# One row instead of sixty-four for the last norm's weight, and the last two weight units in four pieces

## What was changed

`g_fin` comes in as one row of 2048 numbers (8 KB) into the first partition of the same tile. POOL writes a row of 64 ones into a place in SBUF that is free by then. In blocks 12 to 15 of `up`, after the second unit, a new step `gain` makes PE multiply the 64 ones by 512 numbers of the row (a 1 x 64 by 1 x 512 float32 matmul), which puts them into 64 rows of a turning bank, and ACT copies that bank over `g_fin`. The multiplications by `g_fin` wait for that copy. Beside this, the unit before END is treated as END is.

```diff
     for i in range(4, D_FF // WIDE):
         for part in range(PARTS["up"]):
             unit("up", i, part)
+            if part == 1 and i >= D_FF // WIDE - 4:
+                do(("gain", i - (D_FF // WIDE - 4)))
...
+PIECED = END - 1
...
-    given("g_fin", (OWN, D))
+    given("g_fin", (1, D))
+    ones = at("ones", 34, [1, OWN])
...
-            if n < END:
+            if n < PIECED:
-                    sp.dma_start(raw[slot][:, c], dram["w_" + kind][i, part, :, c]).then_inc(piece_in[j], 16)
+                    sp.dma_start(raw[slot][:, c], dram["w_" + kind][i, part, :, c]).then_inc(piece_in[4 * (n - PIECED) + j], 16)
-                sp.dma_start(g_fin[:], dram["g_fin"]).then_inc(gfin_in, 16)
+                sp.dma_start(g_fin[0:1, :], dram["g_fin"]).then_inc(gfin_in, 16)
...
+        pool.wait_ge(unit_done, LAST_UNIT["ba", 3] + 1)
+        pool.memset(ones[:], 1.0).then_inc(ones_ok, 1)
...
-            if n == END:
+            if n >= PIECED:
+        def gain(q):
+            b, use = PLACE["gain", q]
+            A.copy(g_fin[:, WIDE * q:WIDE * q + WIDE], turned(act, ("gain", q))[0:OWN, :]).then_inc(drained[b], 1)
...
-                dve.wait_ge(gfin_in, 16)
+                b, use = PLACE["gain", i]
+                dve.wait_ge(drained[b], use + 1)
...
+        def gain(q):
+            pe.wait_ge(gfin_in, 16)
+            pe.wait_ge(ones_ok, 1)
+            dst = free(("gain", q))
+            T.matmul(dst[0:OWN, :], ones[:], g_fin[0:1, WIDE * q:WIDE * q + WIDE], start=True, stop=True).then_inc(turn_done, 1)
```

More of the change, by code:

```diff
@@ L265, in place_banks @@
                 take("all", F_BANKS, (kind, i)) if kind in ("ik", "rx", "v") else take("own", T_BANKS, (kind, i))
-        elif st[0] in ("turn", "index_sum", "turn_u2", "mlp_dup"):
+        elif st[0] in ("turn", "index_sum", "turn_u2", "mlp_dup", "gain"):
             take("turn", turning, st)
@@ L360, in build @@
     sem = nc.alloc_semaphore
-    const_in, mask_in, dist_in, gfin_in, h_in, out_st = (sem(n) for n in (
-        "const_in", "mask_in", "dist_in", "gfin_in", "h_in", "out_st"))
+    const_in, mask_in, dist_in, gfin_in, ones_ok, h_in, out_st = (sem(n) for n in (
+        "const_in", "mask_in", "dist_in", "gfin_in", "ones_ok", "h_in", "out_st"))
     x_in = [sem(f"x_in{t}") for t in range(TT)]
     raw_in = [sem(f"raw_in{r}") for r in range(len(RAW_PLACES))]
-    piece_in = [sem(f"piece_in{j}") for j in range(len(PIECES))]
+    piece_in = [sem(f"piece_in{j}") for j in range(2 * len(PIECES))]
     piece_hi, piece_lo = sem("piece_hi"), sem("piece_lo")
@@ L483, in hi @@
             slot, use, _before = RAW_PLACE[n]
-            if n == END:
+            if n >= PIECED:
                 place_free(act, n, HI_PLACE)
                 for j, c in enumerate(PIECES):
-                    act.wait_ge(piece_in[j], 16)
+                    act.wait_ge(piece_in[4 * (n - PIECED) + j], 16)
                     A.copy(w_hi[HI_PLACE[n][0]][:, c], raw[slot][:, c]).then_inc(piece_hi, 1)
@@ L713, in _ @@
                 "k_out": k_out, "expo": expo, "pt_out": pt_out, "pu_out": pu_out, "yb_out": yb_out,
-                "mlp_root": mlp_root, "use_u2": use_u2, "finish": finish}
+                "mlp_root": mlp_root, "use_u2": use_u2, "gain": gain, "finish": finish}
         converted = 2
@@ L731, in lo @@
             slot, w = RAW_PLACE[n][0], width(n)
-            if n == END:
+            if n >= PIECED:
                 for j, c in enumerate(PIECES):
-                    dve.wait_ge(piece_hi, j + 1)
+                    dve.wait_ge(piece_hi, 4 * (n - PIECED) + j + 1)
                     V.tensor_tensor(w_lo[slot][:, c], raw[slot][:, c], w_hi[HI_PLACE[n][0]][:, c].bitcast(F32),
@@ L1010, in finish @@
             c = slice(WIDE * 3, D)
+            b, use = PLACE["gain", 3]
+            dve.wait_ge(drained[b], use + 1)
             V.scalar_tensor_tensor(out=h[0:OWN, c], in0=h[0:OWN, c], scalar=rs3[0:OWN, :], in1=g_fin[:, c],
@@ L1116, in unit @@
                 return
-            if 1 < n < END:
+            if 1 < n < PIECED:
                 pe.wait_ge(lo_ready, SPLIT_RANK[n] - 1)
@@ L1171, in unit @@
                     k = count * part + kk
-                    if n == END:
-                        pe.wait_ge(piece_lo, kk + 1)
+                    if n >= PIECED:
+                        pe.wait_ge(piece_lo, 4 * (n - PIECED) + kk + 1)
                     if n == 1:
@@ L1243, in mlp_dup @@
             T.matmul(dst[:, 0:4], fold[0:OWN, :], sq2[0:OWN, :], start=True, stop=True).then_inc(turn_done, 1)
-        does = {"mlp_dup": mlp_dup, "unit": unit, "turn": turn, "index": index, "index_sum": index_sum, "scores": scores, "pt": pt,
+        def gain(q):
[3 more added lines that the diff above has]
+            T.matmul(dst[0:OWN, :], ones[:], g_fin[0:1, WIDE * q:WIDE * q + WIDE], start=True, stop=True).then_inc(turn_done, 1)
+        does = {"mlp_dup": mlp_dup, "gain": gain, "unit": unit, "turn": turn, "index": index, "index_sum": index_sum, "scores": scores, "pt": pt,
                 "turn_u2": turn_u2}
@@ L1304 @@
         "w_up": rows(a["up"][0]), "w_dn": rows(a["dn"][0]),
-        "g_fin": np.ascontiguousarray(np.broadcast_to(np.asarray(norm_final_g), (OWN, D))),
+        "g_fin": np.ascontiguousarray(np.asarray(norm_final_g)).reshape(1, D),
     }
```

## The program it belongs to

```python
u = rms_norm(h, norm_mix_g)
rx, rgate, q, k, v, iq, ik, iw, gate_a, gate_b = split(u @ w_in)
ya = rg_lru(conv(rx)) * gelu(rgate)
yb = dsa_sparse_attention(q, k, v, iq, ik, iw, slopes)   # top 128 keys of an index score
mixed = sigmoid(gate_a) * (ya @ w_branch_rnn) + sigmoid(gate_b) * (yb @ w_branch_attn)
h = h + mixed @ w_out
u = rms_norm(h, norm_mlp_g)
h = h + square(relu(u @ w_mlp_up)) @ w_mlp_down          # 2048 -> 8192 -> 2048
return rms_norm(h, norm_final_g)                         # norm_final_g: 2048 numbers
```

## Baseline

| | |
|---|---|
| time, median of 3 runs | 913.47 us (902.31 to 918.4) |
| the profiled execution | 907.1 us |
| span of its slowest core (core 2) | 905.3 us |
| spans of the 8 cores | 890.9 to 905.3 us |
| busy, share of the span | PE 87%, DVE 74%, ACT 66%, POOL 1% |
| moved by DMA | 265.18 MB on this core, mean 293 GB/s |

### Its profile

The page is one execution under the profiler, slowest core; times in us unless marked ns, Lnnn a source line. Parts: engine busy times, 40 slices in busy tenths (PEclk is TensorE's granted clock), DMA queues, the critical chain, the costliest instruction groups (busy, mean ns, idle before and its releaser), DMA issues.

```text
span 905.3 us, 9603 instructions; the slowest of 8 cores (890.9 to 905.3 us)
## 1 busy us (share of the span) xinstructions
PE 783.5 (87%) x3734; PEld 618.8 (68%) x3734; DVE 666.3 (74%) x522; ACT 600.3 (66%) x561; POOL 12.3 (1%) x14
## 2 busy tenths in 40 slices
PE   8999999988999999999998889897777667676765
PEld 8888878876888888789986556675555444444443
DVE  4856968788988775523379878997777777677775
ACT  5938885987644554634367778997777666565664
POOL 0500000000000000000000000000000000000000
PEclk9999999999989899999999989999999999999998
DMA  9757675679796988999799999999999999999991
GB/s 273 252 158 238 189 241 172 223 232 294 276 307 214 316 324 257 341 340 339 290 319 335 332 340 340 340 321 329 342 341 336 335 338 342 337 328 338 340 360 48
DMA packets 37804, 265.18 MB, mean 293 GB/s; under 512 B 4224, under 2 KB 4480, under 8 KB 5888
## 3 DMA queue, kind: packets, MB, share of 16 engines
q1 hardware_dynamic: 37472, 264.05, 87.6%
q10 hardware_dynamic: 288, 0.52, 0.2%
HBM read 264.03 MB, written 0.52 MB: 292 GB/s over the span
## 4 chain that ended last, share of the span: by engine, by line
PE 44%; DMA 35%; DVE 10%; ACT 8%; issue 3%; ACTq 0%; DVEq 0%
DMA raw<-w_dn 23%; DVE w_lo L747 9%; DMA raw<-w_up 7%; PE bank L1044 7%; PE bank L1046 7%; PE bank L1045 7%; PE bank L1176 6%; PE bank L1177 6%; ACT w_hi L498 5%; PE bank L1094 3%; PE bank L1104 3%; DMA raw<-w_ga 2%; PE bank L1067 2%; PE bank L1192 1%; DMA raw<-w_rg 1%
## 5 line engine op out<-in xcount | busy, mean ns | idle before, releaser
L747 DVE TENSOR_TENSOR w_lo<-raw,w_hi 128x2048 fp32r<-128x2048 f32 x227 | 507.7, 2253 | 162.2 <-ACT w_hi L498 161.3
L498 ACT CAST w_hi<-raw 128x2048 fp32r<-128x2048 f32 x227 | 423.5, 1876 | 156.4 <-DMA raw<-w_dn 66.9
L1176 PE MATMUL bank<-w_hi,hid 128*128 128x512 f32 x256 | 107.2, 419 | 58.1 <-DVE w_lo L747 58.1
L1176 PE MATMUL bank<-w_hi,u 128*128 128x512 f32 x256 | 108.7, 424 | 30.7 <-DVE w_lo L747 29.7
L1176 PEld LDWEIGHTS bank<-w_hi,hid 128*128 128x128 f32 x256 | 47.9, 187 | 94.4 <-DVE w_lo L747 86.0
L1177 PE MATMUL bank<-w_lo,u 128*128 128x512 f32 x256 | 102.0, 399 | 0.0
L1177 PE MATMUL bank<-w_lo,hid 128*128 128x512 f32 x256 | 100.5, 393 | 0.0
L1176 PE MATMUL bank<-w_hi,u_with_own 128*128 128x512 f32 (+1 forms) x240 | 96.8, 405 | 1.1 <-DVE w_lo L747 1.1
L1177 PE MATMUL bank<-w_lo,u_with_own 128*128 128x512 f32 (+1 forms) x240 | 94.2, 395 | 0.0
L1176 PEld LDWEIGHTS bank<-w_hi,u 128*128 128x128 f32 x256 | 49.1, 192 | 60.3 <-DVE w_lo L747 49.4
L1044 PE MATMUL bank<-u_with_own,w_hi 128*128 128x512 f32 x144 | 57.0, 396 | 0.0
(11 more groups left out here) (183 smaller groups left out, 1004.1 us busy)
## 6 DMA issues: line engine op xcount, KB each, us to landing
raw<-w_up SPq DMA_DIRECT2D x64, 1024.0 KB, 27.9
raw<-w_dn SPq DMA_DIRECT2D x63, 1024.0 KB, 33.9
raw<-w_ga SPq DMA_DIRECT2D x16, 1024.0 KB, 9.5
raw<-w_gb SPq DMA_DIRECT2D x16, 1024.0 KB, 9.0
raw<-w_wo SPq DMA_DIRECT2D x16, 1024.0 KB, 11.3
raw<-w_rg SPq DMA_DIRECT2D x8, 1024.0 KB, 11.0
raw<-w_rx SPq DMA_DIRECT2D x8, 1024.0 KB, 9.2
raw<-w_iq SPq DMA_DIRECT2D x8, 1024.0 KB, 7.8
```

What stands on the lines that cost most here:

```text
L498: A.copy(w_hi[HI_PLACE[n][0]][:, 0:width(n)], raw[slot][:, 0:width(n)]).then_inc(hi_ready, 1)
L747: V.tensor_tensor(w_lo[slot][:, 0:w], raw[slot][:, 0:w], w_hi[HI_PLACE[n][0]][:, 0:w].bitcast(F32), ALU.subtract).then_inc(lo_ready, 1)
L1176: T.matmul(dst[:, 0:cols], a[:, k], wh[:, kk], start=k == 0, stop=False)
```

## Measured

Run time went down by 0.55%.

The changed kernel is faster by a little: its time over that of the kernel before is **0.9945, 95% interval 0.9918 to 0.9972**, which is 2.5 to 7.5 us less, 5.0 in the middle. Its runs were 896.33, 897.40, 899.52 and 913.62 us, median 898.46; the runs before had by then a median of 913.92. Worked back from the ratio, the kernel before enters it with about 902.5 us, close to the lowest of its four timed runs (902.31; the others took 913.47 to 918.40), so this first comparison has the narrowest base of the three.

The account below looks back on a forecast made before the run. The prediction took load bytes to bound the stage to the end, with one late DMA engine and PE's matmuls last. Load -1.5, copies 0, pieces -0.5 sum to -2.0 us: 908.3 us from a middle of 910.3, range 900 to 918.

Parts of the forecast that it names:

- The load's -1.5 us: Weight load in the full queue: shrinking 512 KB to 8 KB saves 1.53 us at 337 GB/s, taken as 1.5.
- the bound of 3.1: Most the smaller weight load could save, 3.1 us, if its 64 rows lay on eight of the sixteen DMA engines.
- The copies' 0: Four ones matmuls on PE and copies on ACT in `up`: hidden, 0 us; uncovered they would cost 6.6 us.
- the 0.2 us that I saw: Thin cover at the first copy: ACT's copy ends about 657.9, the rounding queued behind it starts at 658.10.
- The pieces' -0.5: END-1 loaded and converted in four pieces at the kernel's end: +0.1 - 0.6 = -0.5 us, bounds +0.3 and -0.75.
- PE's 0.63: At the end PE goes from END-2 to END-1 without a break, finishing 0.63 us earlier.
- The +0.1 for smaller rows: END-1's load in rows of 2 KB: one MB takes 2.65 us instead of 2.51, so +0.1 us.
- DVE is full, and the pieces don't make it faster: DVE's subtractions at the end: eight pieces, four per 2.49 us, done at 894.1 against 893.99 before.
- A fixed price per load in series: Rival, chance 0.04: the three added piece loads each pay 2.5 us in series, +7.6 us, giving 912.7 or 915.9.
- The stall of the copies: Rival, chance 0.06: ACT waits at copies for PE while landed units queue; 2.3 to 6.6 us lost, 911.7 or 914.9.
- Only the last engine counts: Rival, chance 0.12: saved bytes end on DMA engines that finish early; only -0.5 us is left, 906.6 or 909.8.
- The pieces do not do what they should: Rival, chance 0.08: DVE's pieces slower than 0.62 us make PE wait, so -1.2 us in all, 905.9 or 909.1.

Follow-up runs that it names:

- Added loads: Kernel before, with the 512 KB weight loaded three times more: as 64 rows 1.0096 (1.0066 to 1.0126), as 128 rows 1.0100 (1.0057 to 1.0144).
- the three comparisons: The whole changed kernel against the kernel before, measured three times: 0.9945 (0.9918 to 0.9972), 0.9979 (0.9952 to 1.0005), 0.9970 (0.9939 to 1.0000).
- the row alone: Kernel before with only the one-row load of `g_fin`, ones matmuls and copies, END-1 whole: 0.9984 (0.9962 to 1.0005).
- the pieces alone: Kernel before with only END-1 in four pieces, the 64-row load kept: 1.0011 (0.9993 to 1.0029).

## Afterwards

### Why the prediction was right or wrong

- **The bound.** Held: roundings wait for loads as before, at the same rate (343 GB/s, 337 before).
- **The load's -1.5 us: the size fits, the reason for it fails.** The price of 512 KB was taken as its bytes at the mean rate. The flaw is in the sentence that chose the value, "since the share of 1.00 says that all sixteen were busy": a full share says that the engines are busy, not at what rate. The load's own window moved 250 GB/s at a share of 1.02. Added loads cost 2.9 and 3.0 us each at the slowest core, near the bound of 3.1 that I had kept, but not by that bound's mechanism, since all sixteen engines stayed busy; the dip explains a part at most. For this one load the removal measured 1.5 us alone and, less the 0.7 of the pieces, 1.2 to 4.3 in the three comparisons, so between the two prices it isn't decided. That the parts came out at the forecast sizes, 1.5 of 1.9 us, is in part luck: the intervals are as wide as the effect.
- **The copies' 0.** Held for the time, with a margin far beyond the 0.2 us that I saw: the reserve is the queue of loads, as the prediction said. The other cover, that ACT's own idle time takes the copy in, held on the slowest core and not on every core: on core 2 a copy waited 3.2 us for PE.
- **The pieces' -0.5.** PE's 0.63 came out as 0.7 in the traces of the slowest cores, by the mechanism given; no time confirms it. The +0.1 for smaller rows is too small to be seen. "DVE is full, and the pieces don't make it faster" held for two units, but not as a rule: with eight pieced units DVE catches up before the last load lands.
- **The rivals.** A fixed price per load in series didn't come: with 32 pieced loads for eight units the kernel got faster. The stall of the copies didn't come. "Only the last engine counts" isn't excluded by the row alone, whose interval includes no gain at all (0.9962 to 1.0005); that added loads do cost time at the end speaks against it. "The pieces do not do what they should" falls by the trace, with eight subtractions in 4.90 us and PE's gap gone, and isn't excluded by the time of the pieces alone (1.0011).
- **What would show it.** PE without a break and eight subtractions of 0.61 us in a row came as written. The absolute time was placed too high, since its middle took in runs that the ratio leaves out.

What stays open: whether taking the load away gives the 1.5 us of its bytes or the 2.9 us that an added one costs, and why an added one costs that whether or not its rate dips.

### What to carry to other kernels

Price a transfer from its own window, not from the stage's mean: here a full DMA share hid a rate that had dropped by a third. At the end of a stream of loads, try the last units in pieces, and enough of them that the slowest converter has caught up with the loads before the last one lands: that made the end 2.1 us shorter than two pieced units did. Short work slipped into ACT and PE behind a deep queue of loads cost nothing that could be measured here, even where it visibly stalled ACT. An effect of 2 us that is as wide as its interval is better looked for in a stretch of the trace than in the total.

### What the runs showed of the hardware

While a load of 64 rows is written, the core's sixteen DMA engines move 203 to 223 GB/s and stay busy (a share of 0.94 to 0.99), where the plain stream moves 337; with the same bytes in 128 rows they move 330 to 345. And with eight pieced units the granted clock of PE fell near the end:

```profile
875.00:880.00 5.00, 3.10 (x9) 2.04 (x9) 3.15 (x5) 3.04 (x5) 0.00 (x0) 0.83 1.01 352
```

PE had stood still for 1.90 us just before, for a late load. In the chain its next matmuls stand 0.43 us apart, and from 881.96 on 0.23 again, which is the lower of its two levels (1.2 and 2.4 GHz) and the upper. By 883.8 PE had caught up with DVE: from there the chain shows it waiting between the pieces again, so the slow stretch cost nothing at the end.
